# Attention output computed turned: values stationary, two heads side by side, denominators turned too

### What is the reference?

```python
def swa_sink_attention(q, k, v, sinks):      # 8 heads of 64, 2 key/value heads, window of 128, blocks of 128
    ...
    p = jnp.exp(s - m)
    p = p / (jnp.sum(p, axis=-1, keepdims=True) + jnp.exp(sink - m))
    o = jnp.einsum('bnhgqk,bnkhd->bnqhgd', p.astype(v.dtype), vv)

def forgetting_attention(q, k, v, log_f):    # 8 heads of 64, causal over all keys
    ...
    p = jax.nn.softmax(s, axis=-1).astype(v.dtype)
    return jnp.einsum('bhqk,bkhd->bqhd', p, v)

out_a = swa_sink_attention(qa, ka, va, sinks)
out_b = forgetting_attention(qf, kf, vf, log_f)
merged = g_a * (out_a @ w_o_swa) + g_b * (out_b @ w_o_fox)
x = x + merged @ w_out
return x + moe_ffn(rms_norm(x, norm2_g), ...)  # 4 of 32 experts for each token
```

### What was edited?

The matrix product with the values is turned: 64 columns of values are stationary and 128 turned probabilities move, and the two heads of a pair write the lower and the upper 64 output partitions of one PSUM bank. So the output comes with its features on the partitions. The sums lie with the tokens on the partitions, and so the reciprocal is now taken over the sums repeated 64 times (128x512 for a block of eight heads), its result is turned by four transposes on TensorE, copied by ScalarE to `r_sb`, and multiplied on VectorE. Each block is split into its high and low part during the following block. The 32 transposes of the output at the end and their eight splits are gone. In a query block the forgetting branch now comes first, and the output projection begins with it too. The turned queries and keys overwrite the unturned ones in `tok` and `k_dup`, and buffers are placed elsewhere.

```diff
-        units = [(c, b, h) for c in reversed(range(NB)) for b in (0, 1) for h in range(8)]
+        units = [(c, b, h) for c in reversed(range(NB)) for b in (1, 0) for h in range(8)]
...
         def turned(s, j):
 
-            bank = ps[:, QKT_BANK[QKT.index((s, j)) % 4], :]
-            return (qaT, kaT, qfT, kfT)[s][:, j, :], bank, (1.0, 1.0, g_fx[:, 0:1], g_fx[:, 1:2])[s]
+            bank = ps[:, QKT_BANK[QKT.index((s, j)) % 4], :].rearrange("p (c n) -> p c n", c=NB)
+            c0 = (0, None, QF, KF)[s]
+            own = k_dup[:, :, j].rearrange("p c a d -> p c (a d)") if s == 1 else tok[:, :, c0 + j * P:c0 + (j + 1) * P]
+            return own, bank, (1.0, 1.0, g_fx[:, 0:1], g_fx[:, 1:2])[s]
...
+        BLOCKS = NU // 8
+
+        def scale_steps(u):
+
+            return 1 if u == BLOCKS - 1 else 2 if width(8 * u + 8) <= 2 * P else 4
+
+        def steps_before(u):
+            return sum(scale_steps(at) for at in range(u))
+
+        def scale_step(p):
+
+            u, s = (p - 1) // 4 - 1, (p - 1) % 4
+            return (u, s) if 0 <= u < BLOCKS - 1 and s < scale_steps(u) else None
+
+        def scale_columns(u, s):
+
+            n = 4 // scale_steps(u)
+            return slice(s * n * P, (s + 1) * n * P), slice((4 - n) * P, 4 * P), 5 if u == BLOCKS - 1 else 4
...
@@ -777,8 +809,21 @@
 
                 act.wait_ge(pT_ps, m + 1)
                 if m >= 2:
-                    act.wait_ge(pv_done, m - 1)
+                    act.wait_ge(pv_done, m // 2)
                 sc.copy(pT_sb[:, 0, 0:width(m)], ps[:, 4, 0:width(m)]).then_inc(pT_even, 1)
+
+            def keep_rden(u, s):
+
+                own, cols, bank = scale_columns(u, s)
+                act.wait_ge(rden_ps, steps_before(u) + s + 1)
+                act.wait_ge(o_scaled, steps_before(u))
+                sc.copy(r_sb[:, own], ps[:, bank, cols]).then_inc(rden_out, 1)
+
+            def keep_high(u):
+
+                ks, cols = heads_of(u)
+                act.wait_ge(o_scaled, steps_before(u + 1))
+                sc.copy(oT_h[:, ks, cols], o_f[:, u % 2, :].rearrange("p (k n) -> p k n", k=4)).then_inc(oT_hi, 1)
...
+                if n % 16 == 15:
                     act.wait_ge(snk_in, n // 16 + 1)
                     sc.activation(snk[:, :], snk[:, :], ACT.Exp).then_inc(snk_exp, 1)
+                if n % 2 and scale_step(n // 2) is not None:
+                    keep_rden(*scale_step(n // 2))
+                if n % 2 and high_after(n // 2) is not None:
+                    keep_high(high_after(n // 2))
             keep_even_turned(NU - 2)
-
-            for k in range(KD):
-                act.wait_ge(oT_ps, k + 1)
-                sc.copy(oT_h[:, k, :], ps[:, k, :]).then_inc(oT_hi, 1)
+            keep_rden(BLOCKS - 1, 0)
+            keep_high(BLOCKS - 1)
...
-            def finish_block(u):
+            def finish_sums(u):
 
                 c, b, _ = units[8 * u]
                 dve.wait_ge(probs, 8 * u + 8)
@@ -1018,13 +1066,27 @@
                 if b == 0:
                     dve.wait_ge(snk_exp, u // 2 + 1)
                     then(v.tensor_tensor(sums, sums, snk[:, :], ALU.add))
-                then(v.reciprocal(rden[:, 8 * u:8 * u + 8], sums))
-                dve.wait_ge(pv_done, 8 * u + 8)
-                v.tensor_tensor(o_tok[:, c, b * QW:(b + 1) * QW].rearrange("p (h d) -> p h d", d=HD),
-                                ps[:, 6 + b, :].rearrange("p (h d) -> p h d", d=HD),
-                                bc(rden[:, 8 * u:8 * u + 8], 2, HD), ALU.mult).then_inc(o_out, 1)
-
-            for p in range(NP + 3):
+                if u >= 2:
+                    dve.wait_ge(rden_ps, steps_before(u - 1))
+                v.reciprocal(rden[:, u % 2], bc(sums, 2, HD)).then_inc(den_ready, 1)
+
+            def scale_heads(u, s):
+
+                own, fox = scale_columns(u, s)[0], units[8 * u][1]
+                if u >= 2 and s == 0:
+                    dve.wait_ge(oT_ready, u - 1)
+                dve.wait_ge(rden_out, steps_before(u) + s + 1)
+                dve.wait_ge(pv_done, 4 * u + own.stop // P)
+                v.tensor_tensor(o_f[:, u % 2, own], ps[:, 6 + fox, own], r_sb[:, own], ALU.mult).then_inc(o_scaled, 1)
+
+            def keep_rest(u):
+
+                ks, cols = heads_of(u)
+                dve.wait_ge(oT_hi, u + 1)
+                v.tensor_tensor(oT_l[:, ks, cols], o_f[:, u % 2, :].rearrange("p (k n) -> p k n", k=4),
+                                oT_h[:, ks, cols].bitcast(F32), ALU.subtract).then_inc(oT_ready, 1)
...
+            for p in range(NP + 1):
...
-                if p >= 6 and (p - 6) % 4 == 0:
-                    finish_block((p - 6) // 4)
-
-            for k in range(KD):
-                dve.wait_ge(oT_hi, k + 1)
-                v.tensor_tensor(oT_l[:, k, :], ps[:, k, :], oT_h[:, k, :].bitcast(F32), ALU.subtract).then_inc(oT_ready, 1)
+                if p >= 4 and p % 4 == 0:
+                    finish_sums(p // 4 - 1)
+                if scale_step(p - 1) is not None:
+                    scale_heads(*scale_step(p - 1))
+                if high_after(p - 1) is not None:
+                    keep_rest(high_after(p - 1))
+            scale_heads(BLOCKS - 1, 0)
+            keep_rest(BLOCKS - 1)
...
-                        q = (qfT if fox else qaT)[rows, h // 2, c * P:(c + 1) * P]
-                        kv = kfT[rows, h // 2, k0 + at:k0 + end] if fox else kaT[rows, h // (HQ // KV), k0 + at:k0 + end]
-                        ins = pe.matmul(ps[:, (n + a) % 4, at:end], q, kv, start=False, stop=(not fox and end == w))
+                        q0 = (QF if fox else 0) + h // 2 * P
+                        blocks = slice((k0 + at) // P, (k0 + end) // P)
+                        if fox:
+                            kv = tok[rows, blocks, KF + h // 2 * P:KF + (h // 2 + 1) * P]
+                        else:
+                            kv = k_dup[rows, blocks, h // (HQ // KV)].rearrange("r c a d -> r c (a d)")
+                        ins = pe.matmul(ps[:, (n + a) % 4, at:end].rearrange("p (c n) -> p c n", n=P), tok[rows, c, q0:q0 + P],
+                                        kv, start=False, stop=(not fox and end == w))
...
-            def unit_values(n):
-                c, fox, h = units[n]
-                u, nk = n // 8, width(n) // P
-                pe.wait_ge((pT_even, pT_odd)[n % 2], n // 2 + 1)
-                if n % 8 == 0 and u >= 2:
-                    pe.wait_ge(o_out, u - 1)
-                v0 = VF + h * HD if fox else VA + h // (HQ // KV) * HD
+            def pair_values(p):
+                c, fox, h = units[2 * p]
+                u, nk = p // 4, width(2 * p) // P
+                pe.wait_ge(pT_even, p + 1)
+                pe.wait_ge(pT_odd, p + 1)
+                if p % 4 == 0 and u >= 2:
+                    pe.wait_ge(o_scaled, steps_before(u - 1))
                 for kb in range(nk):
-                    ins = pe.matmul(ps[:, 6 + fox, h * HD:(h + 1) * HD], pT_sb[:, n % 2, kb * P:(kb + 1) * P],
-                                    tok[:, c + 1 - nk + kb, v0:v0 + HD], start=(kb == 0), stop=(kb == nk - 1))
+                    for a in (0, 1):
+                        v0 = VF + (h + a) * HD if fox else VA + h // (HQ // KV) * HD
+                        ins = pe.matmul(ps[a * HD:(a + 1) * HD, 6 + fox, h // 2 * P:(h // 2 + 1) * P],
+                                        tok[:, c + 1 - nk + kb, v0:v0 + HD], pT_sb[:, a, kb * P:(kb + 1) * P],
+                                        start=(kb == 0), stop=(kb == nk - 1))
                 ins.then_inc(pv_done, 1)
+
+            def rden_columns(u, s):
+
+                own, cols, bank = scale_columns(u, s)
+                pe.wait_ge(den_ready, u + 1)
+                for at in range(4 // scale_steps(u)):
+                    h, c0 = own.start // HD + 2 * at, cols.start + at * P
+                    ins = pe.transpose(ps[:, bank, c0:c0 + P], rden[:, u % 2, h:h + 2, :].rearrange("p h d -> p (h d)"),
+                                       ident[:, :])
+                ins.then_inc(rden_ps, 1)
 
             pe.wait_ge(c_ready, 1)
             pe.wait_ge(group_out, QKV_OUT + N_GATE)
@@ -1554,21 +1636,17 @@
             for p in range(NP + 2):
                 if p < NP:
                     pair_scores(p)
+                if p >= 2:
+                    pair_values(p - 2)
+                if scale_step(p - 1) is not None:
+                    u, s = scale_step(p - 1)
+                    pe.wait_ge(rden_out, steps_before(u) + s + 1)
+                if scale_step(p) is not None:
+                    rden_columns(*scale_step(p))
                 if 1 <= p <= NP:
                     unit_transposes(2 * p - 2)
...
-
...
-            for k in range(KD):
-                if k % 4 == 0:
-                    pe.wait_ge(o_out, 2 * NB - 1 + k // 4)
-                for c in range(NB):
-                    ins = pe.transpose(ps[:, k, c * P:(c + 1) * P], o_tok[:, c, k * P:(k + 1) * P], ident[:, :])
```

(67 more changed lines are left out.)

### What did one profiled run look like?

The page is one execution under the profiler, slowest core; times in us unless marked ns, Lnnn a source line. Parts: engine busy times, 40 slices in busy tenths (PEclk is TensorE's granted clock), DMA queues, the critical chain, the costliest instruction groups (busy, mean ns, idle before and its releaser), DMA issues.

```text
span 1440.1 us, 27408 instructions
## 1 busy us (share of the span) xinstructions
PE 1373.1 (95%) x11227; PEld 661.0 (46%) x11227; DVE 746.5 (52%) x1472; ACT 220.5 (15%) x398; POOL 185.6 (13%) x234
## 2 busy tenths in 40 slices
PE   6999999999989999999999999999999999999997
PEld 5888887878962333333232322323232232323233
DVE  5213735666256575545646544564654456565444
ACT  4224435552220000000000000000000000000000
POOL 2001400000002021020211202021120202112020
PEclk9999999999999999999999999999999999999999
DMA  6231320002778999999999999999999999999992
GB/s 191 88 117 62 114 88 1 2 30 88 278 284 328 413 382 415 402 413 409 415 415 405 418 397 410 415 408 415 408 415 396 416 416 410 414 397 420 404 408 116
DMA packets 59127, 447.27 MB, mean 311 GB/s; under 512 B 8592, under 2 KB 26032, under 8 KB 34480
## 3 DMA queue, kind: packets, MB, share of 16 engines
q1 hardware_dynamic: 55904, 435.96, 75.7%
q0 software_dynamic: 3072, 10.49, 2.3%
q10 hardware_dynamic: 112, 0.28, 0.1%
HBM read 442.51 MB, written 4.19 MB: 310 GB/s over the span
## 4 chain that ended last, share of the span: by engine, by line
PE 76%; DMA 20%; DVE 2%; ACT 1%; issue 1%; SPq 0%; DVEq 0%; ACTq 0%
PE ps L1715 31%; DMA gu_head<-in_w_gate_up_dram 12%; PE ps L1754 10%; DMA gu_tail<-in_w_gate_up_dram 7%; PE ps L1681 7%; PE ps L1409 3%; PE ps L1411 3%; PE ps L1410 3%; PE ps L1762 2%; PE ps L1546 2%; PE ps L1433 2%; PE ps L1435 2%; PE ps L1434 2%; PE ps L1400 1%; PE ps L1402 1%; PE ps L1401 1%
## 5 line engine op out<-in xcount | busy, mean ns | idle before, releaser
L1715 PE MATMUL ps<-gu_head,xT 128*32 128x512 f32 x2304 | 257.2, 594 | 2.7 <-DMA gu_head<-in_w_gate_up_dram 2.6
L1257 DVE TENSOR_TENSOR x_tok<-x_tok,ps 128x1024 f32<-128x1024 f32 x68 | 82.7, 1221 | 255.6 <-PE ps L1681 255.6
L1715 PE MATMUL ps<-gu_head,xT_odd 128*32 128x512 f32 x1536 | 169.9, 597 | 3.5 <-DVE act_gu L1221 3.4
L845 ACT ACTIVATE act_s<-act_gu 128x768 f32<-128x768 f32 (+1 forms) x32 | 23.6, 738 | 930.1 <-DVE act_gu L1232 930.1
L1715 PEld LDWEIGHTS ps<-gu_head,xT 128*32 128x32 f32 x2304 | 70.9, 110 | 169.1 <-issue 157.2
L1221 DVE STREAM_TRANSPOSE act_gu<-ps 128x512 f32<-128x512 f32 x80 | 57.0, 714 | 140.1 <-PE ps L1715 135.5
L641 POOL DMA_INDIRECT xg<-h_dram,idx_g x32 | 70.0, 2188 | 442.9 <-DVE row_all L1190 442.9
L1754 PE MATMUL ps<-dn_even,aT 128*32 128x512 f32 x1024 | 116.1, 594 | 0.0
L882 DVE TENSOR_TENSOR st_l<-st_w,st_h 128x2048 fp32r<-128x2048 f32 x25 | 57.3, 2293 | 113.0 <-ACT st_h L705 113.0
L1754 PE MATMUL ps<-dn_odd,aT 128*32 128x512 f32 x1024 | 113.2, 594 | 2.2 <-DVE aT L1240 2.2
L1715 PEld LDWEIGHTS ps<-gu_head,xT_odd 128*32 128x32 f32 x1536 | 49.7, 111 | 119.9 <-issue 115.0
(11 more groups left out here) (367 smaller groups left out, 2037.3 us busy)
## 6 DMA issues: line engine op xcount, KB each, us to landing
gu_head<-in_w_gate_up_dram SPq DMA_DIRECT2D x96, 2048.0 KB, 23.6
gu_tail<-in_w_gate_up_dram SPq DMA_DIRECT2D x32, 2048.0 KB, 20.4
dn_even<-in_w_down_dram SPq DMA_DIRECT2D x32, 2048.0 KB, 25.0
dn_odd<-in_w_down_dram SPq DMA_DIRECT2D x32, 2048.0 KB, 21.2
st_w<-in_w_in_dram SPq DMA_DIRECT2D x17, 1024.0 KB, 5.3
st_w<-in_w_out_dram SPq DMA_DIRECT2D x4, 1024.0 KB, 5.1
x_tok<-in_x_dram SPq DMA_DIRECT2D x4, 512.0 KB, 6.5
st_w<-in_w_o_swa_dram SPq DMA_DIRECT2D x4, 512.0 KB, 3.4
```

What stands on the lines that cost most here:

```text
L1257: v.tensor_tensor(x_tok[:, c, :].rearrange("p (h n) -> p h n", h=2), x_tok[:, c, :].rearrange("p (h n) -> p h n", h=2), ps[:, banks, :], A ...
L1715: ins = pe.matmul(ps[j * GROUP:(j + 1) * GROUP, n, :], rows_of(i)[:, k, n * GROUP:(n + 1) * GROUP], gu_columns(k, j), start=(k == 0), stop ...
```

### What were the times without the change?

| | before |
|---|---|
| median of 3 runs | 1442.57 us (1439.03 to 1442.97) |
| profiled execution: own time / span | 1442.16 us / 1440.1 us |
| PE busy | 1373.1 us (95%) |
| PE weight load busy | 661.0 us (46%) |
| DVE busy | 746.5 us (52%) |
| ACT busy | 220.5 us (15%) |
| mean granted TensorE clock | 0.991 of full speed |
| mean DMA rate | 311 GB/s |

### What was expected?

The prediction took attention to be bound by TensorE (busy 77.24 of 78.10 us). Stalls of 24 us less TensorE's net gain of 11 made 13 us slower, less 2 for overlap at the end: 1453.5 us, range 1432 to 1466.

### What happened to the run time?

The edit cost 1.8% of the run time.

| | before | after |
|---|---|---|
| median | 1440.98 us (1439.03 to 1442.97, 4 runs) | 1467.50 us (1465.64 to 1468.08, 4 runs) |
| ratio to before | | 1.0179 (95% interval 1.0166 to 1.0191) |
| profiled execution: own time / span | 1442.16 us / 1440.1 us | 1468.08 us / 1466.2 us |
| PE / PEld busy | 1373.1 / 661.0 us | 1379.3 / 653.0 us |
| DVE / ACT busy | 746.5 / 220.5 us | 771.7 / 223.0 us |

The change made the kernel 26.5 us slower, 1.8%. In the two profiled executions the spans differ by 26.1 us, 22.1 of which lie in the attention stage of the last row.

The account below looks back on a forecast made before the run.

Parts of the forecast that it names:

- the price of the reciprocal: VectorE in attention: 512 elements at 5.1 ns each above an addition's 1 ns, 3.3 us each, 27 us in all.
- the stalls: TensorE in attention, held up by each reciprocal: about 2.3 us of stall and 0.7 us behind it, 8 times, 24 us.
- the narrow blocks: Attention's narrow blocks, where VectorE had 3 us free in 7.2, lose most.
- TensorE's gain: TensorE in attention: 14 us less for the value product, 3 us more for added transposes, net gain 11 us.
- the value product: TensorE in attention: two heads on the two halves bring 128 columns to about 53 ns, an estimated 14 us less.
- the transposes of the reciprocals: TensorE in attention: 28 added transposes at some 0.11 us, 3 us more.
- the overlap at the end: End of attention overlapping with the other branch's projection: 2 us less.

### Why was the prediction right on the way and wrong on the size?

**Main cause.** The kernel became slower because the reciprocal is now taken after the sums have been repeated 64 times, over 128x512 instead of 128x8. One took 3.35 us on VectorE, 26.8 us in all, and with the reciprocal put back to 8 elements and its result copied out, everything else of the change in place, the kernel took 1437.4 us, against 1467.5 after and 1441.0 before. So the reciprocal costs 30.2 us, and the rest of the change brings about 3 to 4. A long reciprocal whose result nobody reads, added to the kernel before, made that one 36.5 us slower. Of the extra time in attention, 20.6 us are work held up with the clock almost always up (stage of 99.4 us with TensorE kept busy by dummy matmuls while it waits, 78.8 us with the short reciprocal), and 7.6 us are TensorE's clock, which was at half for 33.2 us of the 107.0 and for 3.4 of the 99.4. Against these stand 6.1 us that the rest of the change brings in the stage (84.9 us before against 78.8).

**Right: the price of the reciprocal.** The prediction took 5.1 ns for each element above an addition's 1 ns, from a reciprocal of 8 (198 ns) and an addition of 8 (157 ns), and came to 3.3 us. It measured 3.35. The rows allowed 5 to 11 ns, and that the lowest slope came so close was partly luck. From 128 to 512 elements it grows from 946 to 3348 ns, 6.3 ns per element, where a multiplication of 128x512 took 0.69 us before. The Trainium skill says in "VectorE: DVE Perf Modes", under "First, the fixed hardware budget", that the reciprocal is an iterative divide with a repeat count of 8; the traces agree that it is far dearer than a plain operation, at 3.35 us against the multiplication's 0.69, about five times.

**Right: the stalls.** The prediction put 2.3 us of stall and 0.7 us behind it on each of 8 blocks, 24 us. TensorE waited 18.7 us for the results, 2.3 us each, and the whole cost without the clock was 20.6 us. So this term was 3.4 us too high.

**Wrong: the clock was left out.** The prediction priced TensorE's work around the stalls at the speed of a stage without stalls. In the trace the clock dropped to 1.2 GHz at four of the waits, three times for 3.4 us, and from 306.2 us, at the last blocks of 128 keys, until 333.5 us, when the output projection was under way. Keeping TensorE busy with dummy matmuls in the waits, and nothing else, made the kernel 10.7 us faster (1456.8 us), 7.6 of them in attention and 1.7 in the projection. This is the largest step missed. The prediction did say that the narrow blocks would lose most; 23.0 of the stage's 33.2 us at half clock lie there. The Trainium skill, in "TensorE: Matmul & The Clock Gate", under "HAM oscillation — how this bites in real kernels", describes waits of TensorE that throttle the clock for the work behind them. The trace agrees in the effect, but not in the size: that section's waits, for DMA, are of about 3 to 5 us, those here, for VectorE, of 2.1 to 2.7 us.

**Wrong: TensorE's gain.** Put at 13 us (14 less for the value product, 3 more for the transposes of the reciprocals, 2 for the overlap at the end), it was 6.1 us for the stage, measured with the short reciprocal and its copy. The product itself did halve: 8 weight loads take 0.42 us, 53 ns each, where they took 0.84, 105 each. But the loads that follow such a group no longer come at once. Weight loads of TensorE in order of time, with the short reciprocal (0.42 us of loads, then a pause):

```profile
247.53 0.42 PEld L1619 LDWEIGHTS ps<-pT_sb,tok 128*64 128x64 f32 x8
248.12 0.42 PEld L1606 LDWEIGHTS ps<-ident,p_sb 128*128 128x128 f32 x4 [0.17 <-issue]
248.70 0.19 PEld L1579 LDWEIGHTS ps<-c_rows,c_pick_r 64*128 64x128 f32 x2 [0.17 <-issue]
```

and before, where the transposes' loads follow, and even overlap, at once:

```profile
240.97 0.97 PEld L1546 LDWEIGHTS ps<-tok,pT_sb 128*128 128x128 f32 x8
241.81 0.47 PEld L1535 LDWEIGHTS ps<-ident,p_sb 128*128 128x128 f32 x4
```

Summed over the stage, the time from the first load of each value group to the next group's first load fell from 31.2 to 22.4 us, 8.8 instead of 14; 8.0 us of the 22.4 are pauses of 0.17 us and more behind the 32 groups. Part of these pauses are new waits: TensorE's weight loads waited 4.3 us in the stage for the reciprocals that ScalarE copies to `r_sb`. The Trainium skill, "TensorEngine Tiling (Array Packing)", "Key Properties", says that a change of tiling mode drains the engine; the pauses stand where half-width tiles give way to full ones, but no run took the mode change away, so that this is their cause was not shown. The other 1.7 us of the missing gain were not traced to a step.

**Sum.** Forecast: 24 - 13 = +11 us, 1453.5 us in all with 1466 as the upper end. Measured: 20.6 + 7.6 - 6.1 = +22.1 us in the stage, and 1467.5 us. The difference is the clock (7.6), the smaller gain (6.9) and the stalls (-3.4). Beside attention come 2.0 us in the projection, whose first 4.3 us ran at 1.2 GHz, 1.6 us of earlier start against it, and 3.6 us from the start of the turns of the residual to the end. The last part isn't settled: in the six profiled executions of this study it took from 1063.0 to 1066.6 us, with the kernel before and the kernel after at the two ends. After, one stretch of 17 us early in it ran at a mean clock of 0.80 where the kernel before had 0.90, some 3.4 us more at 1.2 GHz; at twice the time for the same work that is an estimated 1.7 us, about half.

### What carries over to other kernels?

Take an expensive elementwise function before the data is repeated, not after: a short reciprocal and a cheap copy did in 0.63 us what the wide reciprocal did in 3.35. Price an addition to an idle engine by what stands behind it in its queue, not by its share of free time: VectorE had 33 us free in 85, and 27 us put there in pieces of 3.35 cost 36. And where a change makes TensorE wait, add the clock to the price: the work behind the stalls can slow down too, and here that was more than a third of what the stalls cost themselves.

### What did the runs show of the hardware?

- The cost of VectorE's reciprocal by free size, in f32: 155 ns for 4 elements, 198 for 8, 946 for 128, 1745 for 256 and 3348 for 512. A copy that repeats 8 values 64 times in SBUF took 427 ns for 512.
- Adding dummy matmuls in TensorE's waits made the kernel 10.7 us faster: the stage ran 3.4 us at 1.2 GHz instead of 33.2.
- Waits of 2.1 to 2.7 us did not bring the clock down each time: it fell at those of 2.07, 2.15, 2.42 and 2.64 us and held behind two of 2.33 us.
- Two heads on the two halves of the output columns did run side by side in f32 (53 ns for a weight load instead of 105), but behind every group of such tiles stood a pause of 0.17 us and more.
